# Column tiles accumulated in two halves of 256 moved columns instead of one of 512

## The diff under test

`fm_tile` goes through its k tiles once for the first 256 columns and then once more for the last 256; `two_tiles` calls a new function that does each of the three products in two halves, one after the other. Where a tile has 256 columns, nothing changes. `LAT` is 256.

```diff
+            def three_halves(outp, whs, wls, xh, xl, first, last):
+
+                cols = range(0, outp.shape[-1], LAT)
+                for w, x in ((whs, xh), (whs, xl), (wls, xh)):
+                    for c in cols:
+                        mm = nc.tensor.matmul(outp[:, c:c + LAT], w, x[:, c:c + LAT],
+                                              start=(first and c == 0 and w is whs and x is xh),
+                                              stop=(last and w is wls), skip_group_check=True)
+                return mm
+
             def fm_tile(v, outp, xh, xl, nk, ready=None, order=None):
                 s = v % H
                 order = order or list(range(nk))
-                for n, k in enumerate(order):
-                    if ready:
-                        ready(k)
-                    mm = three(outp, whi[:, s, k * P:(k + 1) * P], wlo[:, s, k * P:(k + 1) * P],
-                               xh(k), xl(k), n == 0, n == nk - 1)
+                cols = outp.shape[-1]
+                for c in range(0, cols, LAT):
+                    for n, k in enumerate(order):
+                        if ready and c == 0:
+                            ready(k)
+                        mm = three(outp[:, c:c + LAT], whi[:, s, k * P:(k + 1) * P], wlo[:, s, k * P:(k + 1) * P],
+                                   xh(k)[:, c:c + LAT], xl(k)[:, c:c + LAT], n == 0, n == nk - 1)
                 return mm
...
                     for n, outp in enumerate((out0, out1)):
                         s = (v + n) % H
-                        mm = three(outp, whi[:, s, k * P:(k + 1) * P], wlo[:, s, k * P:(k + 1) * P],
-                                   xh(k), xl(k), k == 0, k == KT - 1)
+                        mm = three_halves(outp, whi[:, s, k * P:(k + 1) * P], wlo[:, s, k * P:(k + 1) * P],
+                                          xh(k), xl(k), k == 0, k == KT - 1)
```

## The program it belongs to

```
for l in range(DEPTH):                      # DEPTH = 2
    hl = rmsnorm(xl, norm1_g[l]) * (1 + sc1) + sh1      # latent tokens
    hc = rmsnorm(xc, norm1_g[l]) * (1 + cs1) + ch1      # context tokens
    yl, yc = token_mixers(hc, hl, w_in[l], w_out[l], ...)   # projection, attention,
    ...                                                     # linear attention, conv, output projection
    if l % 2 == 0:
        f = swiglu(h2, ffn_w_gu[l // 2], ffn_w_down[l // 2])     # h2: context and latent tokens
    else:
        f = moe_swiglu(h2, router_w[l // 2], ...)                # h2: latent tokens alone
def swiglu(t, w_gu, w_down):
    g, u = jnp.split(t @ w_gu, 2, axis=-1)
    return (jax.nn.silu(g) * u) @ w_down
```

## The kernel as it stood

| | |
|---|---|
| time, median of 3 runs | 1377.87 us (1376.61 to 1380.57) |
| span of the profiled execution | 1371.0 us |
| TensorE busy | 1281.2 us, 93% |
| TensorE weight loads busy | 1008.9 us, 74% |
| VectorE busy | 812.5 us, 59% |
| ScalarE busy | 694.3 us, 51% |
| TensorE's share of the chain that ended last | 82% |
| matmuls, and as many weight loads | 7072 |

### Profiler output for the unedited kernel

The page is one execution under the profiler, slowest core; times in us unless marked ns, Lnnn a source line. Parts: engine busy times, 40 slices in busy tenths (PEclk is TensorE's granted clock), DMA queues, the critical chain, the costliest instruction groups (busy, mean ns, idle before and its releaser), DMA issues.

```text
span 1371.0 us, 19632 instructions
## 1 busy us (share of the span) xinstructions
PE 1281.2 (93%) x7072; PEld 1008.9 (74%) x7072; DVE 812.5 (59%) x1187; ACT 694.3 (51%) x987; POOL 116.3 (8%) x86
## 2 busy tenths in 40 slices
PE   4899987899999999999999987798999999999997
PEld 1588754458688888888886974476888888888876
DVE  2352467753533332332336666767988988988896
ACT  5652332652622311322326443455877877787784
POOL 2200000003011100111120000020000000000070
PEclk9999989999999999999999998999999999999999
DMA  9432246246222321323221354647999999999995
GB/s 357 139 108 92 92 158 241 94 174 259 75 93 98 127 83 62 107 93 121 94 69 55 124 168 158 243 153 283 401 354 367 400 362 359 400 371 360 379 389 205
DMA packets 96847, 283.30 MB, mean 207 GB/s; under 512 B 8704, under 2 KB 10256, under 8 KB 96528
## 3 DMA queue, kind: packets, MB, share of 16 engines
q1 hardware_dynamic: 90880, 264.27, 53.3%
q0 software_dynamic: 3600, 12.58, 2.5%
q10 hardware_dynamic: 2304, 5.58, 1.0%
HBM read 270.86 MB, written 11.53 MB: 206 GB/s over the span
## 4 chain that ended last, share of the span: by engine, by line
PE 82%; DVE 7%; ACT 5%; issue 2%; DMA 2%; SPq 0%; ACTq 0%; DVEq 0%
PE ps L758 13%; PE ps L759 13%; PE ps L760 13%; PE ps L1203 6%; PE ps L1204 6%; PE ps L1205 6%; PE ps L1220 3%; PE ps L1222 3%; PE ps L1218 3%; PE ps L735 2%; PE ps L851 2%; PE ps L852 2%; PE ps L853 2%; DMA raw<-in_w_mod 1%; DVE wlo L631 1%
## 5 line engine op out<-in xcount | busy, mean ns | idle before, releaser
L631 DVE TENSOR_TENSOR wlo<-raw,whi 128x1024 fp32r<-128x1024 f32 (+2 forms) x271 | 351.0, 1311 | 234.7 <-ACT whi L626 233.0
L626 ACT ACTIVATE whi<-raw 128x1024 fp32r<-128x1024 f32 (+2 forms) x271 | 298.2, 1107 | 201.4 <-PE ps L760 138.0
L758 PE MATMUL ps<-hhi,whi 128*128 128x512 f32 (+1 forms) x736 | 276.9, 376 | 7.2 <-DVE hlo L1858 5.6
L759 PE MATMUL ps<-hlo,whi 128*128 128x512 f32 (+1 forms) x736 | 273.8, 372 | 0.0
L760 PE MATMUL ps<-hhi,wlo 128*128 128x512 f32 (+1 forms) x736 | 273.8, 372 | 0.0
L758 PEld LDWEIGHTS ps<-hhi,whi 128*128 128x128 f32 x736 | 139.5, 190 | 42.5 <-issue 11.1
L760 PEld LDWEIGHTS ps<-hhi,wlo 128*128 128x128 f32 x736 | 139.7, 190 | 26.6
L759 PEld LDWEIGHTS ps<-hlo,whi 128*128 128x128 f32 x736 | 139.9, 190 | 26.1
L631 DVE TENSOR_TENSOR xlo<-raw,xhi 128x1024 fp32r<-128x1024 f32 (+1 forms) x98 | 134.5, 1376 | 29.1 <-ACT xhi L626 28.2
L626 ACT ACTIVATE xhi<-raw 128x1024 fp32r<-128x1024 f32 (+1 forms) x98 | 114.3, 1168 | 38.1 <-PE ps L1222 19.6
L1203 PE MATMUL ps<-whi,hs_hi 128*128 128x512 f32 (+1 forms) x256 | 95.3, 372 | 0.9 <-DVE hs_lo L2237 0.9
(11 more groups left out here) (339 smaller groups left out, 2058.2 us busy)
## 6 DMA issues: line engine op xcount, KB each, us to landing
raw<-in_w_gu SPq DMA_DIRECT2D x230, 512.0 KB, 5.9
raw<-in_w_dn SPq DMA_DIRECT2D x80, 704.0 KB, 8.3
raw<-in_w_mod SPq DMA_DIRECT2D x68, 512.0 KB, 4.5
raw<-in_w_fm SPq DMA_DIRECT2D x32, 512.0 KB, 3.5
raw<-in_w_out SPq DMA_DIRECT2D x16, 512.0 KB, 3.7
y_rows<-zrow POOLq DMA_DIRECT2D x1, 5120.0 KB, 20.6
mraw<-in_w_mod SPq DMA_DIRECT2D x8, 512.0 KB, 6.4
raw<-in_w_tg SPq DMA_DIRECT2D x8, 512.0 KB, 3.4
```

The source lines that it names most:

```text
L626: nc.scalar.activation(high(v)[:, 0:cols], src[:, 0:cols], ACT.Copy).then_inc(hi_ready, 1)
L631: nc.vector.tensor_tensor(low(v)[:, 0:cols], landed_in(v)[0][:, 0:cols], high(v)[:, 0:cols].bitcast(F32), ALU.subtract).then_inc(lo_ready, 1)
L758: nc.tensor.matmul(outp, whs, xh, start=first, stop=False)
L759: nc.tensor.matmul(outp, whs, xl, start=False, stop=False)
```

## Measured

New time over old: 0.9931, so faster.

| | before | after |
|---|---|---|
| time, median | 1377.34 us | 1366.18 us (1364.79 to 1370.63, 4 runs) |
| ratio after to before | | 0.9931, 95% interval 0.9908 to 0.9954 |
| span of the profiled execution | 1371.0 us | 1368.8 us |
| TensorE busy | 1281.2 us | 1276.6 us |
| weight loads busy | 1008.9 us | 1108.4 us |

The kernel is faster by 0.5 to 0.9%: the ratio, 0.9931, stands for about 9.5 us, and the two medians lie 11.2 us apart. The execution that was profiled after the change was the slowest of its four (1370.63 us), so its span shows less of the gain than the medians do.

A forecast was written before the change was run, and what follows sets the result against it. TensorE was taken to bound the kernel where the change acts. A gain of about 8 us from shorter distances between starts, less 1 us allowed for two first tiles, gave 1371 us, range 1360 to 1387.

The forecast's parts named there:

- The bound: Layer 0's dense feed-forward: TensorE busy throughout 550 to 722 us, so time is matmul count times distance between starts.
- The two prices: 512-column matmuls split: two halves take 0.2267 or 0.2356 us against 0.2333; times 2256, 15 us less or 5 us more.
- The share of each price: Split matmuls: the shorter distance expected for somewhat more than half of them, a gain of about 8 us.
- The small waits: First down tile asks for its last k tile sooner, first output projection tile reaches attention 1.4 us earlier; 1 us for both.
- The way to the other side: Longer distance throughout because the weight load limits back-to-back halves, plus instruction-stream stalls: about 1385 us; chance of slower 0.20.

## Looking back

### Why the prediction was right, and which term was mis-sized

**Main cause.** The change made the kernel about 9.5 us faster because two fp32r matmuls of 256 moved columns, each with its own weight load, start every 113.3 ns, together 226.7 ns, where one of 512 columns takes 233.3 ns, in a stage in which TensorE is the limit. The dense feed-forward of layer 0 has 1584 such matmuls and was 8.6 us shorter in the trace of the changed kernel, of 8.8 us in all tiles of layer 0. With halves in the feed-forward alone the kernel took 1368.6 us, a ratio of 0.994 to the kernel before; with halves everywhere else alone the ratio was 0.999, with a 95% interval that includes 1.

**The bound.** The prediction said that TensorE sets the time in the feed-forward and that the price is the distance between starts, not the duration of a row. This held: with halves TensorE was still busy in all of the 172 us from 378 to 550 us, so the greater number of instructions added no gap there. The durations (394 ns for 512 columns, 276 ns for 256) would have said 158 ns more for each pair, over 350 us in all, and the kernel got faster.

**The two prices.** The prediction took 113.3 and 117.8 ns per half from layer 1, whose tiles had 256 columns already, a saving of 6.6 ns or a loss of 2.3 ns per former matmul. Both appeared in layer 0 exactly so: a tile of gate or up took 5.44 or 5.65 us in place of 5.60. The Trainium skill ("TensorE: Matmul & The Clock Gate", Back-to-back issue gap) gives for the isolated matmul a warm distance of columns / 2.4 GHz plus 2.5 ns, which is 215.8 ns for 512 columns and 109.2 ns for 256, and for a stream of pairs of weight load and matmul, which this kernel has, about 131 ns at 512 columns and 81 ns at 128. By the first, taken as an estimate, the halves would have been 2.5 ns dearer for each pair, a loss of 5.6 us over 2256 pairs. The traces agree with neither here: 233.3 ns at 512 columns, 113.3 ns at 256 and 111.5 ns at 128 were measured, and the measurement decides.

**The share of each price: the term that was mis-sized.** The prediction put "somewhat more than half" of the matmuls at the shorter distance and the gain at about 8 us; its two prices give 8 us only with two thirds at the shorter one. In the profiled execution of the changed kernel it was about three quarters of layer 0's (536 of 720 groups of three): 536 x 3 x 6.6 ns less 184 x 3 x 2.3 ns is 9.3 us, against 8.8 us summed from the tiles. In another trace, with halves in the feed-forward alone, all of that stage ran at the shorter distance and gave 10.5 us. In every trace with halves there, most of layer 0's projection ran at the longer one, so they gained nothing. The share had no row behind it and differed from trace to trace, so it is in part luck that the predicted gain came this near.

**The small waits.** The prediction set 1 us aside for two first tiles that ask for their last inputs sooner; little of it was needed. The first down tile of the feed-forward took 7.48 us, as each tile after it, with no wait for its last k tile. The first tile of the output projection went from 5.70 to 5.72 us where the next ones gained 0.16 us each, so the earlier meeting with the attention part cost at most 0.2 us.

**The way to the other side.** The prediction named the weight load as what might limit back-to-back halves. It doesn't at 256 columns, where 113.3 ns lies on the line through 233.3 ns for 512 and 173.3 ns for 384, but it is close: with four quarters of 128 columns the kernel took 1893.6 us, and matmuls and loads both came every 111.5 ns, only 2 ns below the 113.3 ns of the halves. Matmuls of the attention part that move only 64 columns, with 128 columns of weights, start every 111 to 112 ns too, which shows that the moved columns don't set this floor. With a split into 384 and 128 columns, which has as many matmuls and loads as the halves, the kernel took 1491.6 us. The Trainium skill (same page, LDWEIGHTS) gives columns / 1.2 GHz for a weight load, 107 ns for 128 columns; the 111.5 ns seen here lie near it.

**Not the order.** With the halves done side by side for each k tile, instead of one half over all k tiles first, the kernel took 1365.7 us, ratio 0.9925, the same within the interval. So the order that the change also brought has no part in its gain that these runs show.

**What stays open.** Why 256 columns start every 113.3 ns in some stretches and every 117.8 ns in others was not found. It isn't fixed by the instructions: the same tiles of layer 1's output projection took 2.72 us in one trace and 2.83 us in another, with the other engines and the DMA equally busy. Moving four transposes to an earlier place, meant to test whether a break in the stream sets it, showed nothing, as the distance was the short one before they came. That kernel took 1376.5 us; in its trace the feed-forward was 5 us longer than in that of the changed kernel, as TensorE waited 4.3 us for the input of the transposes and then ran at 1.2 GHz for some microseconds. Nor is it shown why 512 columns take 20 ns more than 512 cycles of 2.4 GHz.

### What to carry to other kernels

Price a change in the shape of matmuls by the distance between starts in a dense stretch of that shape, never by the duration of a row, and look for two such stretches, since the distance can have two values. A split of the moved columns was free here only while each part took longer than the weight load it brought, 111.5 ns; 256 columns were just above that, and quarters of 128 made the kernel 37% longer. A gain of 3% per matmul moves the whole kernel only by the share of the stage in which TensorE never waits.

### What the runs showed of the hardware

- A column can cost more than a cycle: in steady fp32r work with a weight load for each matmul, 256, 384 and 512 columns started every 113.3 (or 117.8), 173.3 (or 176.7) and 233.3 ns at a granted clock of 1.00. From 256 to 512 columns that is 120 ns more, where 256 cycles of 2.4 GHz are 106.7 ns.
- The cost of 512 columns isn't one number either: in those tiles of layer 0's projection where the activations are the stationary operand and the weights are moved, 8 starts took 1.83 us in a trace, 228.8 ns each, and not 233.3.
- Back-to-back loads of 128 by 128 fp32r weights came every 111.5 ns, whether 128 or only 64 columns were moved behind them, though each has a duration of 192 ns in its row: durations of loads overlap as those of matmuls do.
- A stretch of 256-column matmuls ran at either 113.3 or 117.8 ns, kept its value over many tiles (240 starts in the projection, over 2700 in the feed-forward), and changed only across a break in the stream.
- After TensorE had been idle for 4.3 us the granted clock read 1.2 GHz for a time: halves then started every 213 ns in place of 113.3.
